# A top-2 mixture of experts: down products moved one round behind, gathers by block, both end passes interleaved one expert apart

## The chip, the core and the metric

The kernel runs on one core of a Trainium2 chip. The metric is the device time of one execution in microseconds (us); lower is better. Engines are named as in the profile: PE (TensorE), DVE (VectorE), ACT (ScalarE), POOL (GpSimd), SP (SyncE, which here only issues the loads of weights).

## The reference, cut to what matters

The model is a two-layer decoder trunk on 256 tokens of 1024 features, all in float32. The first layer is attention with a convolution and a dense SwiGLU; the second is a state-space mixer followed by the mixture of experts, and the change touches only that last part:

```python
logits = hf @ router_w + router_b                  # 256 tokens, 8 experts
top_p, top_i = lax.top_k(softmax(logits), 2)       # two experts for each token, shares normed to 1
for e in range(8):                                 # hidden width 3584
    out = out + gates[:, e:e+1] * (silu(hf @ w_gate[e]) * (hf @ w_up[e])) @ w_down[e]
```

The kernel sends each expert only the tokens that chose it. Counted from the reference's routing of its own inputs, experts 0 to 7 get 34, 162, 69, 44, 6, 58, 84 and 55 tokens. In blocks of 32 that is 2, 6, 3, 2, 1, 2, 3 and 2 blocks, 21 in all.

## The kernel before, in words

Tokens of an expert are packed into blocks of 32 (`BLK`). An expert has at least `LEAST = 2` blocks, so expert 4 has a second, empty one, and there are 22 blocks. `items` holds the running number of blocks up to each expert (`upto` once an engine has loaded it into registers).

The expert weights, 352 MB, don't fit on the chip. They pass through once, in seven rounds (`ROUNDS`) of 512 hidden columns. In a round each expert has three loads of 2 MB ("pairs" of ring pieces): two with its gate and up weights (`GU = 2`) and one with its down weights (`DN = 1`); in all 7 x 8 x 3 = 168 loads. SP issues them in this order into a ring of 7 pairs (`RING = 14` pieces), to which two more come (`more`) from load `MORE_AT = 24` on. A load waits until the pair that lay in its place has been used by the last block of its expert (`gu_done`, `down_done`).

For one block in one round, the engines do this:

- POOL copies the block's gathered tokens from `hg` to `hbuf` (`load_block`, L1572).
- PE multiplies them with the gate and up weights (`gate_up`, L727: 64 recorded matmuls) into PSUM bank 0.
- ACT takes the silu of the gate half (L991), DVE multiplies it with the up half (`gate_hid`, L1034, 128x128) and turns it into `hidT` (`turn_hid`, L1441).
- PE multiplies `hidT` with the down weights (`e_down`, L736: 32 recorded matmuls) into bank 1.
- DVE adds that to the block's sum in `acc` (`keep`, L1445 in the first round, then L1034, 128x256).

`e_down` runs one block late: PE does `gate_up` of block j, then `e_down` of block j-1. In the last round a `scatter` (L745: 16 recorded matmuls) follows for block j-2; it adds the finished block, weighted by its gates, to the output in PSUM banks 4 to 7. It reads `accb` (`keep_last`, which adds the last part to the block's sum) and `gtb` (`gate_rows`, three DVE operations). Each has one buffer only.

Before the first round and between its experts stand seven `gather`s (L707) of 128 places (four blocks) each: 32 recorded matmuls of 128x128, whose result ACT copies to `hg` (L811, 128x1024). PE runs nothing else while it waits for that copy and for `hbuf`. `spread_turn` makes the rows that `gate_rows` compares with. `spin` is a run of matmuls whose result nobody reads.

Of the kernel before, what the change touches and what calls it, by code (L numbers as in the profile page):

```python
# [34 lines left out]
LEAST = 2  # L35
SLOT = 128
UPTO = [min(8 * (e + 1), 14 + 2 * e) if e else 8 for e in range(EXPERTS)]
MOST = UPTO[-1]
GATHERS = MOST * BLK // SLOT
GATHERED = [-(-n * BLK // SLOT) for n in UPTO]  # L40
GATHER_AT = [range(GATHERED[e - 1] if e else 0, GATHERED[e]) for e in range(EXPERTS)]
# [3 lines left out]
assert T <= 8 * BLK and MOST == 2 * T // BLK + LEAST * (EXPERTS - 2)  # L45
# [13 lines left out]
MORE, MORE_AT = 2, EXPERTS * STEP  # L59
# [6 lines left out]
C_EPS, C_QUAD = 1153, 1154  # L66
C_THR, C_E1, C_E32, C_SID = 1155, 1161, 1169, 1185
# [68 lines left out]

def pair_plan():

    plan, last, queue = [], {}, list(range(RING // 2))
    for n in range(PAIRS):  # L140
        if n < RING // 2:
            s = n
        elif MORE_AT <= n < MORE_AT + MORE:
            s = RING // 2 + n - MORE_AT
            queue.append(s)
        else:
            s = queue.pop(0)
            queue.append(s)
        plan.append((s, last.get(s)))
        last[s] = n  # L150
    return plan


PAIR_PLAN = pair_plan()
# [5 lines left out]
def trunk_kernel(nc, xt_in, pos_in, cols_in, consts_in, ssm_in, dense_in, expert_in, ssm_scr, out):  # L160
    ctx = ExitStack()
    with ctx:
# [9 lines left out]
        arena = sb("arena", MOST * 256 + MORE * 2 * PIECE + 1612 + MOST * 256)  # L172
# [4 lines left out]
        extra = arena[:, MOST * 256 + MORE * 2 * PIECE:MOST * 256 + MORE * 2 * PIECE + 1612]  # L177
        acc = arena[:, MOST * 256 + MORE * 2 * PIECE + 1612:]
        ssm_par, bb, pows, phasor = acc[:, 0:2048], acc[:, 2048:3072], acc[:, 3072:4096], acc[:, 4096:6144]
# [66 lines left out]
        hg = arena[:, 0:MOST * 256]  # L246
        h_tm, sel, places, spread = more[:, 0:2048], more[:, 2048:3840], more[:, 3840:4736], more[:, 4736:5760]

        o = 0

        def take(n):
            nonlocal o
            o += n
            assert o <= 1612
            return extra[:, o - n:o]

        hbuf, hidT, reps = take(256), take(SLOT), take(1024)
        e_act_b, e_hid_b = stat[:, 0:SLOT], stat[:, SLOT:2 * SLOT]
        gtmp, accb, gtb = consts[:, 0:256], consts[:, 496:752], consts[:, 752:1008]
        r = [take(16) for _ in range(7)]  # L260
        r2 = [take(2) for _ in range(8)]
        over, nbs = take(48), [take(8) for _ in range(3)]
# [42 lines left out]
        (pick_exp, pos_ready, items_ready, places_ready, sel_ready,) = [sem(n) for n in "pick_exp pos_ready items_ready places_ready sel_ready".split()]  # L305
        (e_gather, hg_ready, spread_ready, spread_psum, reps_ready, more_full0, more_full1) = [sem(n) for n in "e_gather hg_ready spread_ready spread_psum reps_ready more_full0 more_full1".split()]
# [8 lines left out]
        def expert_at(rnd, e):  # L315

            return (rnd * EXPERTS + e) * STEP
# [22 lines left out]
        def blocks_upto(eng):  # L340

            return [eng.value_load(items[0:1, e:e + 1], min_val=LEAST * (e + 1), max_val=UPTO[e]) for e in range(EXPERTS)]

# [4 lines left out]
        def _(sp):  # L348
# [25 lines left out]
            for n in range(RING // 2, PAIRS):  # L374
                prior = PAIR_PLAN[n][1]
                if prior is None:
                    sp.wait_ge(e_gather, GATHERS)
                    sp.wait_ge(spread_psum, 1)
                else:
                    step, k = divmod(prior, STEP)  # L380
                    rnd, e = divmod(step, EXPERTS)
                    sp.wait_ge(gu_done if k < GU else down_done, upto[e] + upto[-1] * rnd)
# [7 lines left out]
        def _(pe):  # L390
# [308 lines left out]
            def gather(g):  # L699

                pe.wait_ge(sel_ready, g + 1)
                if g >= 2:
                    pe.wait_ge(hg_ready, g - 1)
                bank = 6 - 2 * (g % 2)
                for c in range(NC):
                    for tt in range(2):
                        mm = pe.matmul(PS[:, bank + c // 4, (c % 4) * SLOT:(c % 4 + 1) * SLOT],  # L707
                                       h_tm[:, tt * D + c * P:tt * D + (c + 1) * P],
                                       sel[:, tt * MOST * BLK + g * SLOT:tt * MOST * BLK + (g + 1) * SLOT], start=(tt == 0), stop=(tt == 1))
                mm.then_inc(e_gather, 1)  # L710

            def spread_turn():

                pe.wait_ge(spread_ready, 1)
                pe.wait_ge(hg_ready, 4)
# [4 lines left out]
            def gate_up(at, fresh):  # L720

                for c in range(NC):
                    if fresh and c % 4 == 0:
                        pe.wait_ge(*pair_full(at + c // 4))
# [6 lines left out]
            def e_down(at):  # L731

                for ch in range(4):
                    w = pair_slot(at + GU)[:, ch * D:(ch + 1) * D]
# [5 lines left out]
            def scatter(first=False, last=False):  # L740

                for h in range(2):
                    for q in range(4):
                        rows = slice(BLK * q, BLK * q + BLK)
                        mm = pe.matmul(PS[:, 4 + q, h * T:(h + 1) * T], accb[rows, h * P:(h + 1) * P], gtb[rows, :],  # L745
                                       start=(first and h == 0), stop=last, skip_group_check=True)
# [8 lines left out]
            for rnd in range(ROUNDS):  # L755
                if rnd == ROUNDS - 1:
# [3 lines left out]
                for e in range(EXPERTS):  # L760
                    at = expert_at(rnd, e)
                    if rnd == 0 and e:
                        for g in GATHER_AT[e]:
                            gather(g)
                        if e == 3:
                            spread_turn()
                    if rnd == 0 and e == 0:
                        pe.wait_ge(hbuf_ready, 1)
                        gate_up(at, True)
                    else:  # L770
                        first = upto[-1] * rnd + upto[e - 1] if e else upto[-1] * rnd
                        pe.wait_ge(hbuf_ready, first + 1)
                        pe.wait_ge(e_hid, first)
                        gate_up(at, True)
                        pe.wait_ge(hidT_ready, first)
                        pe.wait_ge(acc_done, first)
                        e_down(at - STEP)
                        if e and rnd == ROUNDS - 1:
                            pe.wait_ge(gt_ready, upto[e - 1])
                            scatter()  # L780
                    pe.wait_ge(*pair_full(at + GU))
                    with pe.Fori(upto[e - 1] + 1 if e else 1, upto[e]) as j:
                        pe.wait_ge(hbuf_ready, j + upto[-1] * rnd + 1)
                        pe.wait_ge(e_hid, j + upto[-1] * rnd)
                        gate_up(at, False)
                        pe.wait_ge(hidT_ready, j + upto[-1] * rnd)
                        pe.wait_ge(acc_done, j + upto[-1] * rnd)
                        e_down(at)
                        if rnd == ROUNDS - 1:
                            pe.wait_ge(gt_ready, j)  # L790
                            scatter()
# [902 lines left out]
```

## Time and profile before

| what | us |
|---|---|
| median of three runs (lowest to highest) | 1532.46 (1532.3 to 1536.86) |
| the profiled execution | 1535.29 |
| its span, first to last instruction | 1533.5 |
| first `gate_up` begins | 629.01 |
| last `scatter` begins | 1514.59 |

The span is what the rows below are measured in; 1.8 us lie outside it. The profiled execution is 2.8 us above the median. A matmul group that the timeline merges has a start and a busy time; the busy time includes the drain of the last matmul, so that the next group begins a little before it ends (a `gate_up` in a running stream is busy for 3.64 to 3.66 us and the next group begins 3.45 us after it). The chain of work shows the 3.45 us. What stands in brackets behind a row is the idle time before it and what ended it.

### The profile page before, as it was taken

The numbers are of one execution on the slowest core, as the hardware profiler recorded it, in microseconds if no ns is written. First come the engines' busy times: TensorE is split into PE (matmuls) and PEld (weight loads), VectorE is DVE, ScalarE is ACT, GpSimd is POOL, SyncE is SP. The second block draws the span as 40 slices with busy tenths as digits, with TensorE's granted clock in tenths as the row PEclk, the third lists the DMA queues.
The fourth block names the chain that finished last, engine by engine and source line by source line (L and its number), as shares of the span: only waits on it lengthen the run. The fifth ranks groups of instructions, "written<-read, shape, count | busy, mean of one in ns | idle before, by whom it ended". The sixth has DMA issues, their size and how long they took to land.

```text
span 1533.5 us, 44915 instructions
## 1 busy us (share of the span) xinstructions
PE 1450.9 (95%) x19976; PEld 1098.9 (72%) x19976; DVE 370.9 (24%) x1026; ACT 160.1 (10%) x382; POOL 137.7 (9%) x230
## 2 busy tenths in 40 slices
PE   5998999999999898899999989989999989999997
PEld 4886888888887787666667767767767767765554
DVE  2715240220112713211111111111111111123334
ACT  3003111111011313100000000000000000000001
POOL 0000042140400000000000000000000000000000
PEclk9999999999999999999999999999999999999998
DMA  9948496657518507448999999999999999999960
GB/s 389 422 149 311 183 362 242 247 192 278 217 56 356 222 10 306 180 165 364 426 426 408 426 426 421 426 427 408 426 427 421 421 426 419 415 425 380 373 280 29
DMA packets 44203, 493.92 MB, mean 322 GB/s; under 512 B 4896, under 2 KB 5152, under 8 KB 5792
## 3 DMA queue, kind: packets, MB, share of 16 engines
q1 hardware_dynamic: 41040, 475.02, 75.5%
q10 hardware_dynamic: 3024, 16.73, 2.7%
q8 instruction: 126, 2.06, 0.5%
q14 instruction: 13, 0.11, 0.0%
HBM read 478.10 MB, written 13.63 MB: 321 GB/s over the span
## 4 chain that ended last, share of the span: by engine, by line
PE 82%; DMA 12%; DVE 3%; issue 1%; ACT 1%; POOLq 0%; SPq 0%; POOL 0%; DVEq 0%
PE PS L727 30%; PE PS L434 20%; PE PS L736 14%; DMA ring<-in_expert_stream 8%; PE PS L588 5%; PE PS L418 2%; DMA arena<-in_expert_stream 2%; DMA ring<-in_dense_stream 2%; PE PS L745 2%; PE PS L707 1%; PE PS L408 1%; PE PS L425 1%; DVE arena L1034 1%; PE PS L558 1%; PE PS L638 1%
## 5 line engine op out<-in xcount | busy, mean ns | idle before, releaser
L727 PE MATMUL PS<-ring,arena 128*32 128x256 f32 x7040 | 405.2, 381 | 24.3 <-DMA ring<-in_expert_stream 12.9
L727 PEld LDWEIGHTS PS<-ring,arena 128*32 128x32 f32 x7040 | 257.0, 110 | 150.7 <-issue 18.1
L434 PE MATMUL PS<-arena,ring 128*128 128x256 f32 x1408 | 316.0, 385 | 5.0 <-ACT arena L837 2.7
L434 PEld LDWEIGHTS PS<-arena,ring 128*128 128x128 f32 x1408 | 270.1, 193 | 46.3 <-issue 4.2
L736 PE MATMUL PS<-ring,arena 128*32 128x256 f32 x4928 | 298.8, 381 | 0.8 <-DVE consts L1034 0.8
L736 PEld LDWEIGHTS PS<-ring,arena 128*32 128x32 f32 x4928 | 184.3, 111 | 85.3 <-issue 4.0
L727 PE MATMUL PS<-arena 128*32 128x256 f32 x2816 | 163.0, 382 | 7.6 <-DMA arena<-in_expert_stream 4.9
L1034 DVE TENSOR_TENSOR stat<-stat,PS 128x128 f32<-128x128 f32 x154 | 44.4, 288 | 506.4 <-ACT stat L991 506.4
L1034 DVE TENSOR_TENSOR arena<-arena,PS 128x256 f32 (+1 forms) x123 | 55.3, 450 | 381.4 <-PE PS L434 241.7
L727 PEld LDWEIGHTS PS<-arena 128*32 128x32 f32 x2816 | 106.7, 110 | 55.1 <-issue 6.5
L1572 POOL COPY arena<-arena 128x256 f32 x153 | 61.3, 401 | 811.3 <-PE PS L727 762.7
L991 ACT ACTIVATE stat<-PS 128x128 f32<-128x128 f32 x154 | 42.9, 278 | 800.2 <-PE PS L727 800.2
L811 ACT ACTIVATE arena<-PS 128x512 f32<-128x512 f32 (+4 forms) x92 | 49.0, 545 | 292.4 <-PE PS L418 73.5
L588 PE MATMUL PS<-arena,ring 128*128 128x256 f32 x352 | 78.5, 381 | 0.0
L588 PEld LDWEIGHTS PS<-arena,ring 128*128 128x128 f32 x352 | 66.2, 190 | 9.6 <-issue 1.0
L418 PE MATMUL PS<-ring,arena 128*32 128x128 f32 x1536 | 52.1, 292 | 14.8 <-DMA consts<-in_consts 10.7
L1034 DVE TENSOR_TENSOR arena<-arena 128x32 f32<-128x32 f32 (+9 forms) x158 | 61.1, 412 | 9.4 <-ACT arena L811 4.9
L418 PEld LDWEIGHTS PS<-ring,arena 128*32 128x32 f32 x1536 | 44.1, 117 | 22.9 <-DMA consts<-in_consts 10.7
L1441 DVE STREAM_TRANSPOSE arena<-stat 128x128 f32<-128x128 f32 x154 | 47.0, 305 | 23.7 <-PE PS L736 23.7
L745 PE MATMUL PS<-consts 32*128 32x256 f32 x384 | 28.3, 410 | 1.9 <-DVE consts L1034 1.9
L707 PEld LDWEIGHTS PS<-arena 128*128 128x128 f32 x224 | 25.5, 192 | 1.7 <-issue 1.6
L745 PEld LDWEIGHTS PS<-consts 32*128 32x128 f32 x384 | 17.8, 188 | 12.4 <-issue 11.8
(182 smaller groups left out, 651.1 us busy)
## 6 DMA issues: line engine op xcount, KB each, us to landing
ring<-in_expert_stream SPq DMA_DIRECT2D x136, 2048.0 KB, 19.1
ring<-in_dense_stream SPq DMA_DIRECT2D x105, 1024.0 KB, 7.6
arena<-in_expert_stream SPq DMA_DIRECT2D x32, 2048.0 KB, 22.8
ssm_scratch<-arena ACTq DMA_DIRECT2D x12, 1024.0 KB, 5.0
ring<-ssm_scratch SPq DMA_DIRECT2D x12, 1024.0 KB, 16.9
arena<-in_xt ACTq DMA_DIRECT2D x1, 1024.0 KB, 13.9
arena<-in_ssm_small ACTq DMA_DIRECT2D x1, 1024.0 KB, 9.7
out_t<-arena ACTq DMA_DIRECT2D x4, 256.0 KB, 2.6
```

Of the source, the lines that this page charges most:

```text
L418: mm = pe.matmul(to[32 * q:32 * q + 32], cond[:, 32 * (4 * h + c):32 * (4 * h + c) + 32], w[:, c, q, :], start=(h == 0 and c == 0), stop=( ...
L434: mm = pe.matmul(PS[:, bank, j * T:(j + 1) * T], w[:, c, j * P:(j + 1) * P], moving[:, c, :], start=(c == 0), stop=(c == NC - 1))
L588: mm = pe.matmul(PS[:, 4 + n // 2, (n % 2) * T:(n % 2 + 1) * T], w[:, j * D + n * P:j * D + (n + 1) * P], f_hid[:, (f % 2) * 512 + j * T:( ...
L707: mm = pe.matmul(PS[:, bank + c // 4, (c % 4) * SLOT:(c % 4 + 1) * SLOT], h_tm[:, tt * D + c * P:tt * D + (c + 1) * P], sel[:, tt * MOST * ...
L727: mm = pe.matmul(PS[32 * q:32 * q + 32, 0, 0:256], hbuf[:, c * BLK:(c + 1) * BLK], w[:, q * 256:(q + 1) * 256], start=(c == 0), stop=(c == ...
L736: mm = pe.matmul(PS[32 * q:32 * q + 32, 1, 0:256], hidT[:, ch * BLK:(ch + 1) * BLK], w[:, q * 256:(q + 1) * 256], start=(ch == 0), stop=(c ...
L745: mm = pe.matmul(PS[:, 4 + q, h * T:(h + 1) * T], accb[rows, h * P:(h + 1) * P], gtb[rows, :], start=(first and h == 0), stop=last, skip_g ...
L811: return act.activation(out_ap, in_ap, ACT.Copy)
L991: return act.activation(e_act_b, PS[:, 0, 0:SLOT], ACT.Silu)
L1034: return dve.tensor_tensor(o_, a, b, op)
L1441: return dve.transpose(hidT, e_hid_b)
L1572: return pool.tensor_copy(hbuf, hg[:, bass.ds(j * 256, 256)])
```

## The change

The down products of round r-1 are done in the steps of round r: a "both" step of an expert does, block by block, `gate_up` of round r and `e_down` of round r-1. So there are eight rounds of steps: a "first" one without `e_down`, six "both" ones, and a "last" one with `e_down` and `scatter` only. "First" steps are interleaved with the "both" steps of round 1, one expert apart, and "last" steps with the "both" steps of round 6. The loads come in the order of use. All hidden blocks are kept (`hid_all`), and DVE copies a block before it turns it. A `gather` now makes one block of 32 (16 recorded matmuls of the shape of `gate_up`'s) in place of `e_down` in the "first" steps, for the block two ahead (`AHEAD = 2`); DVE turns and copies it and makes the next block's selection. `LEAST` becomes 1, so that expert 4 has one block. The two more pairs come into use from load 41 on. `spin(9, 3)` becomes `spin(5, 3)`, and PE loads its eight registers before the first `gather` and not after the second. DVE loads eight registers and not one.

```diff
-LEAST = 2
+LEAST = 1
+AHEAD = 2
-MORE, MORE_AT = 2, EXPERTS * STEP
+MORE, MORE_AT = 2, 41
+def expert_steps():
+    steps = []
+    for e in range(EXPERTS + 1):
+        if e < EXPERTS:
+            steps.append(("first", 0, e))
+        if e:
+            steps.append(("both", 1, e - 1))
+    steps += [("both", rnd, e) for rnd in range(2, ROUNDS - 1) for e in range(EXPERTS)]
+    for e in range(EXPERTS + 1):
+        if e < EXPERTS:
+            steps.append(("both", ROUNDS - 1, e))
+        if e:
+            steps.append(("last", ROUNDS, e - 1))
+    return steps
+def pair_order():
+    order = []
+    for kind, rnd, e in EXPERT_STEPS:
+        if kind != "last":
+            order += [("gu", rnd, e, k) for k in range(GU)]
+        if kind != "first":
+            order += [("dn", rnd - 1, e, 0)]
+    return order
...
             for n in range(RING // 2, PAIRS):
                 prior = PAIR_PLAN[n][1]
...
+                    kind, rnd, e, _ = PAIR_ORDER[prior]
+                    if kind == "gu":
+                        sp.wait_ge(gu_done, upto[e] + gate_ups_ahead(upto, rnd, e) + 1)
+                    else:
+                        sp.wait_ge(down_done, upto[e] + downs_ahead(upto, rnd, e))
                 load_pair(n)
...
+            def gather(pick, bank):
+                for tt in range(2):
+                    for q in range(4):
+                        mm = pe.matmul(PS[32 * q:32 * q + 32, bank, 0:256], pick[:, tt * BLK:(tt + 1) * BLK],
+                                       h_tm[:, tt * D + q * 256:tt * D + (q + 1) * 256], start=(tt == 0), stop=(tt == 1))
+                mm.then_inc(e_gather, 1)
...
-            spin(9, 3)
-            pe.wait_ge(htm_ready, 4)
-            gather(0)
-            gather(1)
+            spin(5, 3)
             pe.wait_ge(items_ready, 1)
             upto = blocks_upto(pe)
+            pe.wait_ge(htm_ready, 4)
+            for b in range(AHEAD):
+                pe.wait_ge(sel_ready, b + 1)
+                gather(picks[b], 2 + b)
+            for kind, rnd, e in EXPERT_STEPS:
+                ups, downs = gate_ups_ahead(upto, rnd, e), downs_ahead(upto, rnd - 1, e)
+                if kind == "last" and e == 0:
+                    pe.wait_ge(part_zeroed, 1)
+                    pe.wait_ge(reps_ready, 1)
+                    scatter(first=True)
+                pe.wait_ge(*pair_full(dn_at(rnd - 1, e) if kind == "last" else gu_at(rnd, e)))
+                with pe.Fori(upto[e - 1] if e else 0, upto[e]) as j:
+                    if kind != "last":
+                        pe.wait_ge(hbuf_ready, j + ups + 1)
+                        pe.wait_ge(e_hid, j + ups + 1)
+                        gate_up(gu_at(rnd, e))
+                    if kind == "first":
+                        pe.wait_ge(sel_ready, j + AHEAD + 1)
+                        pe.wait_ge(hg_ready, j + AHEAD)
+                        gather(picks[0], 2)
+                    else:
+                        pe.wait_ge(*pair_full(dn_at(rnd - 1, e)))
+                        pe.wait_ge(hidT_ready, j + downs + 1)
+                        pe.wait_ge(acc_done, j + downs + 1)
+                        e_down(dn_at(rnd - 1, e))
+                    if kind == "last":
+                        pe.wait_ge(gt_ready, j + 1)
+                        pe.wait_ge(acc_done, j + downs + 2)
+                        scatter()
+                if kind == "first" and e == 0:
+                    spread_turn()
...
             # DVE
+            def turn_hid(j, m):
+                dve.tensor_copy(hid_back_b, hid_block(j)).then_inc(hid_back, 1)
+                dve.wait_ge(hid_back, m)
+                dve.transpose(hidT, hid_back_b).then_inc(hidT_ready, 1)
+            for kind, rnd, e in EXPERT_STEPS:
...
+                with dve.Fori(upto[e - 1] if e else 0, upto[e]) as j:
+                    if kind != "first":
+                        turn_hid(j, j + downs + 1)
+                    if kind != "last":
+                        dve.wait_ge(silu_ready, j + ups + 1)
+                        if kind == "both":
+                            dve.wait_ge(hidT_ready, j + downs + 1)
+                        gate_hid(j).then_inc(e_hid, 1)
+                    if kind == "first":
+                        dve.wait_ge(e_gather, j + AHEAD + 1)
+                        dve.transpose(gathered, PS[:, 2, 0:256]).then_inc(gather_turned, 1)
+                        dve.wait_ge(gather_turned, j + 1)
+                        dve.tensor_copy(wide_block(hg, j + AHEAD), gathered).then_inc(hg_ready, 1)
+                        picked(picks[0], places[:, bass.ds((j + AHEAD + 1) * BLK, BLK)], j + AHEAD + 2).then_inc(sel_ready, 1)
+                    if kind == "both":
+                        dve.wait_ge(down_done, j + downs + 1)
+                        keep(wide_block(acc, j), rnd - 1).then_inc(acc_done, 1)
+                    if kind == "last":
                         dve.wait_ge(e_scat, j + 1)
+                        gate_rows(j)
+                        dve.wait_ge(down_done, j + downs + 1)
+                        keep_last(j)
```

ACT's seven copies of gathered tokens go; its silu loop stays, and the copy of `reps` comes after the 21st silu. The host lays out the gate and up weights in the rows that the new gather gives, and the stream in the new order; each load is as large as before.

## Rows read from the trace of the kernel before

**Rows 1.** The page: span, and DMA share and throughput in 40 slices.
```profile
span 1533.5 us, 44915 instructions
...
DMA  9948496657518507448999999999999999999960
GB/s 389 422 149 311 183 362 242 247 192 278 217 56 356 222 10 306 180 165 364 426 426 408 426 426 421 426 427 408 426 427 421 421 426 419 415 425 380 373 280 29
```

**Rows 2.** Windows of the expert stage: engines' busy us, granted clock, DMA share, GB/s.
```profile
1000.00:1100.00 100.00, 96.00 (x1745) 68.32 (x1741) 16.76 (x54) 5.02 (x18) 7.20 (x18) 0.98 1.00 420
...
1400.00:1480.00 80.00, 80.00 (x1408) 46.85 (x1408) 28.49 (x76) 3.35 (x12) 4.81 (x12) 1.00 0.91 378
```

**Rows 3.** Timeline of PE where it waits for weights, rounds 3 and 6.
```profile
1022.49 2.95 PE L727 MATMUL PS<-ring,arena 128*32 128x256 f32 x32 [2.57 <-DMA ring<-in_expert_stream]
...
1382.14 1.93 PE L727 MATMUL PS<-ring,arena 128*32 128x256 f32 x32 [1.89 <-DMA ring<-in_expert_stream]
```

**Rows 4.** The chain in order of time: start us, us, what; rounds 0 and 6.
```profile
653.40 3.45 PE PS L727 x64
656.86 1.73 PE PS L736 x32
658.58 3.45 PE PS L727 x64
...
1393.79 3.59 PE PS L727 x64
1400.18 3.59 PE PS L727 x64
```

**Rows 5.** Timeline, first blocks of the stage: start us, busy us, engine, line.
```profile
611.73 6.76 PE L425 MATMUL PS<-consts 128*128 128x256 f32 x18
...
621.50 1.65 DVE L1428 TENSOR_SCALAR arena<-consts,arena 128x128 f32<-128x128 f32 x8
...
629.01 3.66 PE L727 MATMUL PS<-ring,arena 128*32 128x256 f32 x64 [3.38 <-issue]
...
633.47 3.66 PE L727 MATMUL PS<-ring,arena 128*32 128x256 f32 x64 [0.80 <-DVE stat L1034]
...
637.18 2.06 SPq L366 DMA_DIRECT2D ring<-in_expert_stream  x2
```

**Rows 6.** Windows at the start of the stage (columns as in rows 2).
```profile
612.00:616.00 4.00, 4.00 (x10) 3.19 (x10) 3.58 (x18) 0.00 (x0) 0.00 (x0) 0.50 0.99 418
616.00:620.00 4.00, 4.00 (x25) 3.58 (x24) 3.86 (x17) 0.00 (x0) 0.00 (x0) 0.87 0.89 381
```

**Rows 7.** All loads of expert weights: microseconds from issue to landing.
```profile
DMA to landing us min/median/max: 7.5/19.3/35.9
```

**Rows 8.** Windows of 10 us around one release of a ring place in round 3.
```profile
1050.00:1060.00 10.00, 10.00 (x192) 7.30 (x188) 1.86 (x6) 0.56 (x2) 0.80 (x2) 1.00 0.95 392
1060.00:1070.00 10.00, 10.00 (x192) 7.27 (x185) 1.72 (x6) 0.56 (x2) 0.80 (x2) 1.00 0.97 395
```

**Rows 9.** SP's issue of the loads after that release.
```profile
1052.10 0.80 SPq L366 DMA_DIRECT2D ring<-in_expert_stream  x2
```

**Rows 10.** Timeline of the last blocks: PE and DVE.
```profile
1501.33 1.15 PE L745 MATMUL PS<-consts 32*128 32x256 f32 x16
...
1502.40 3.66 PE L727 MATMUL PS<-ring,arena 128*32 128x256 f32 x64
...
1509.63 1.93 PE L736 MATMUL PS<-ring,arena 128*32 128x256 f32 x32 [0.77 <-DVE consts L1034]
...
1514.59 1.97 PE L745 MATMUL PS<-consts 32*128 32x256 f32 x16 [1.95 <-DVE consts L1034]
```

**Rows 11.** Groups by shape, 640 to 1517 us: busy us, mean ns | idle before.
```profile
L1034 DVE TENSOR_TENSOR arena<-arena,PS 128x256 f32 x110 | 46.4, 422 | 139.8 <-PE PS L736 139.8
L1441 DVE STREAM_TRANSPOSE arena<-stat 128x128 f32<-128x128 f32 x152 | 46.4, 305 | 23.7 <-PE PS L736 23.7
...
L717 PE MATMUL PS<-consts,arena 128*128 128x128 f32 x8 | 1.1, 280 | 0.0
```

More of the change, by code:

```diff
@@ L244, in trunk_kernel @@
         sig = ust
-        hg = arena[:, 0:MOST * 256]
-        h_tm, sel, places, spread = more[:, 0:2048], more[:, 2048:3840], more[:, 3840:4736], more[:, 4736:5760]
-        o = 0
+        hg = arena[:, 0:(MOST + AHEAD) * 256]
+        h_tm, picks, spread = more[:, 0:2048], [more[:, 2048 + 64 * i:2112 + 64 * i] for i in range(2)], more[:, 2176:3200]
+        places = more[:, 4608:4608 + 7 * P]
+        hbuf, reps = extra[:, 0:256], extra[:, 256:1280]
+        e_act_b, hidT = stat[:, 0:SLOT], stat[:, SLOT:2 * SLOT]
+        gtmp, accb, gtb = consts[:, 0:256], consts[:, 496:752], consts[:, 752:1008]
+        gathered, hid_back_b = accb, iota
+        o = 256
         def take(n):
@@ L253, in take @@
             o += n
[L254 to L259, printed above, removed]
+            assert o <= C_ONE or C_SEL <= o - n < o <= C_ALL
+            return consts[:, o - n:o]
         r = [take(16) for _ in range(7)]
+        o = C_SEL
         r2 = [take(2) for _ in range(8)]
[L262 removed]
+        over, nbs = take(56), [take(8) for _ in range(3)]
         slot_of = [take(2) for _ in range(2)]
@@ L738, in e_down, with scatter @@
                 mm.then_inc(down_done, 1)
-            def scatter(first=False, last=False):
+            def scatter(first=False):
                 for h in range(2):
@@ L745, in scatter @@
                         mm = pe.matmul(PS[:, 4 + q, h * T:(h + 1) * T], accb[rows, h * P:(h + 1) * P], gtb[rows, :],
-                                       start=(first and h == 0), stop=last, skip_group_check=True)
+                                       start=(first and h == 0), stop=False, skip_group_check=True)
                 mm.then_inc(e_scat, 1)
-            spin(9, 3)
-            pe.wait_ge(htm_ready, 4)
-            gather(0)
-            gather(1)
+            spin(5, 3)
             pe.wait_ge(items_ready, 1)
             upto = blocks_upto(pe)
-            for rnd in range(ROUNDS):
-                if rnd == ROUNDS - 1:
+            pe.wait_ge(htm_ready, 4)
[5 more added lines that the diff above has]
+                if kind == "last" and e == 0:
                     pe.wait_ge(part_zeroed, 1)
@@ L759, in _ @@
                     scatter(first=True)
[L760 to L769, printed above, removed]
-                    else:
[L771 to L791, printed above, removed]
```

221 lines of the change are left out of this document (85 added, 136 removed).

## The prediction

> **What bounds the kernel now.** First the page's slices: from the 21st on, DMA stands at 9 and moves 415 to 427 GB/s until shortly before the end; before that it is uneven [rows 1]. The windows say the same of round 3: DMA share 1.00, PE busy 96 of 100 us [rows 2]. Two full engines: which one waits? In the timeline PE stops in the middle of expert 1's first `gate_up` and waits for weights, 2.57 us in round 3 and still 1.89 us in round 6 [rows 3]. The first landing is that of load 77, the second that of load 149, so a load takes (1382.14 - 1022.49) / 72 = 4.995 us, and a round of 24 loads 119.9 us. PE's own work is 3.45 + 1.73 = 5.18 us per block [rows 4], 114.0 us for 22 blocks. So until load 149 the stream of weights sets the time, and PE has 5.9 us a round to spare. After it PE sets the time: a block of the last round takes 6.39 us [rows 4], DMA share falls to 0.91 [rows 2], and the last `scatter` of a block begins at 1514.59 and is busy 1.97 us, to 1516.56 [rows 10]. The output of the kernel follows, 17 us that the change leaves alone.
>
> So three things count: when the stream begins to flow without a break, its pace, and how much PE work is left once the last load that PE waits for has landed.
>
> **Block count.** One block fewer saves PE 5.18 us a round, 36.3 us in seven. In rounds that wait for the stream this only lengthens PE's wait. It counts in the end alone.
>
> **The start.** `spin` has 18 instructions in 6.76 us from 611.73 on [rows 5]; ten take 3.76, to 615.5. PE's register loads, after which the first `gate_up` had stood idle 3.38 us [rows 5], now come here: 618.9. Two gathers follow. Each is 16 instructions of `gate_up`'s shape, a quarter of 3.45 = 0.86 us; but the granted clock is 0.50 here (1.2 of 2.4 GHz), and rose near 617 only because `spin` ran through [rows 6], so I take twice that: 622.5 with the drain. The first `gate_up`, partly at the low clock, ends near 627.0 (3.66 to 7.3 us). DVE meanwhile turns the second gather (128x256, estimated 0.44 from 0.305 for half of it [rows 11]), makes the eight spread rows (1.65 us [rows 5]) and loads eight registers (as PE's, 3.4 to 3.5 us): 628.2. Its product with the up half waits behind these, and PE for the product: second `gate_up` from 628.6 to 632.3. Full clock gives 630.6; the low clock throughout 634.2. Before, it was 633.47 to 637.13 [rows 5].
>
> From there to the first release that the stream needs without a break, PE's order is: a gather 0.86, the eight transposes of `spread_turn` 1.0 (busy 1.1 [rows 11], less the drain), expert 1 "first" 6 x (3.45 + 0.86) = 25.9, expert 0 "both" 2 x 5.18 = 10.4, expert 2 "first" 3 x 4.31 = 12.9, expert 1 "both" to its last `gate_up` 5 x 5.18 + 3.45 = 29.4: 712.7. I count nothing for waits inside these blocks: `gate_up` to the next `gate_up` through silu and product took 0.80 us of idle PE [rows 5], under the gather's 0.86; behind PE's wait for `hg_ready` and `sel_ready` stand the gather and all later blocks, but DVE has 3.45 us for turning, copying and four small selections (0.44 + 0.42 + under 1 us). That margin is thin; a rival below.
>
> Load 17 takes the place freed at 712.7 and lands 7.5 us later, the least that a load took [rows 7]: 720.2. Before, load 17 stood at 1022.49 - 60 x 4.995 = 722.8, counted back. So the stream gains 2.6 us. The gathers of before, with PE's waits for ACT's copies, also lay ahead of load 17; what their removal gives, expert 1 takes back, since its six blocks now pass PE twice ahead of load 17, in "first" and in "both".
>
> **The middle.** Same loads, same size, same number: pace 4.995. Two smaller effects. Where a release comes late the pace dips, to 392 and 395 GB/s in two windows of a round [rows 8], after expert 1's release at 1052.10 [rows 9], 29.6 us behind the landing of its gate and up weights. Now its first block waits for the down load behind these (5.0 us), then 1.93 + 4 x 5.18 + 3.45: 31.1 us. Four rounds x 1.5 us is at most 6; I take 2, since most places are filled earlier. The two pairs that come at load 41 and not at 24 find the stream already flowing: 0, at worst one more dip. SP's queue holds the down load of an expert behind its gate and up loads as before. DVE's copy ahead of each turn (estimated 0.2 to 0.3, from the turn of the same shape [rows 11]) lies under `gate_up`'s 3.45.
>
> **The end.** The load that PE last waits for is the same as before, expert 1's second in round 6, but it is now number 141: 1382.14 - 8 x 4.995 - 2.6 + 2 = 1341.6. The down load behind it lands at 1346.6. From there PE has no more waits for weights, since its work for an expert is longer than 4 loads. It does:
>
> - `e_down` of that block 1.93, and 18 blocks x 5.18 = 93.2: to 1441.8.
> - The first `scatter`, 1.07 (1501.33 to 1502.40 [rows 10]).
> - 21 "last" blocks. Here `scatter` needs `keep_last` of the same block, which needs `e_down`; PE has nothing else to issue. `e_down` is busy 1.91; the way from PE through one DVE addition back to PE cost 0.77 [rows 10]; `scatter` 1.07: 3.75 each, 78.8. `gate_rows`, three operations of 128x256 on DVE, 1.3 us at 0.42 [rows 11], fits under `e_down`. Before, the same work of a block took 6.39 - 3.45 = 2.94 and never waited.
> - Entering "last" from "both", `e_down` has no `gate_up` ahead of it: 0.5 us for `keep` [rows 11] and its signals, 0.75 for copy, turn and theirs, 1.25 six times, 0.2 once behind the first `scatter`: 7.7.
> - Low clock after the long wait at load 141: a half `gate_up` took 2.95 us and not 1.93 in round 3 [rows 3]; the wait now is longer, so 1.5.
>
> 1441.8 + 1.07 + 78.8 + 7.7 + 1.5 = 1530.8 against 1516.56: 14.2 us later. On the profiled execution's 1535.29 that gives 1549.5, on the median 1546.7. The sense of it: down work of 21 blocks moves from where the stream hides it to behind the stream, and 0.77 us of each block lies open.
>
> **A rule against the change.** After 1.89 us of idle PE the half `gate_up` took 1.93, after 2.57 us 2.95 [rows 3]: waits of 0.77 us should leave the clock full. The Trainium skill, in "TensorE: Matmul & The Clock Gate", section "A second HAM failure mode: psum-queue depth-cycling", says that PE idling briefly but often between groups of matmuls makes its clock swing between the two levels. No run here shows such a series of short waits. By the row the "last" blocks cost 78.8 us; by the rule at worst 59 us more (third rival).
>
> **Rivals.**
>
> - *The stream gets faster.* Its place is expert 1's release, which would stop holding loads back. For it: windows without dips show 426 to 428 GB/s, 2.097 MB / 427 = 4.91 us a load; expert 4 is shorter. Over 124 loads 10.5 us less, and my 2 go: 1546.7 - 12.5 = 1534.2, no change. Against it: the release comes 1.5 us later.
> - *PE was the bound, so the block count pays.* For it: PE is busy 96 of 100 us [rows 2]. 36.3 us less on the forecast: 1510.4, faster. It decides if no wait for weights is left in rounds 2 to 5. Against it: [rows 3], and load 141 would have to land 38 us sooner than the pace allows.
> - *The clock falls in the "last" steps.* 21 x (1.73 + 1.07) = 59 more: 1605.5.
> - *"First" blocks wait.* The margin of 0.06 us is gone and each of the 11 blocks ahead of load 17 waits about 1 us (all of DVE's 1.8 us in the open would be 20): 1557.7.
>
> **Numbers.** Forecast 62%, faster stream 16%, PE the bound 10%, clock 5%, waiting "first" blocks 7%. 0.3%, 4.6 us, is about what a measurement tells from no change. So faster 0.10, same 0.16, slower 0.74. The forecast's own range is 1538 to 1556: start -1.7 to +1.9, dips -2 to +4, the 0.77 us from 0.6 to 0.9, entries +-2, each added up partly. The range reaches from the faster stream to the first-block rival, 1533 to 1559; the PE rival, the clock and a part of the waits stay out.
>
> **What would show it.** Right: waits of PE for weights longer in the middle rounds, about 11 us a round (119.9 - 21 x 5.18); the landing of load 141 near 1342; no such wait later; in the end "last" blocks 3.75 us apart, each with a gap of about 0.8 us ahead of `scatter` put down to DVE; the last load landed some 60 us before the end. Wrong: a stream with a round under 118.5 us; "first" blocks more than 4.4 us apart; a "last" block near 2.9 (the wait is covered) or near 6 us (clock); a first `gate_up` before 619 or after 624.

## The result and the profile after

The changed kernel took 1551.12 us (median of 4 runs, 1546.29 to 1553.84), the kernel before beside it 1533.13 us (4 runs, 1532.3 to 1536.86). The ratio is 1.0109 with a 95% interval of 1.0078 to 1.0141: slower, by about 17 us. The forecast was 1546.7 us, the range 1533 to 1559. The profiled execution took 1549.79 us; its span is 14.5 us longer than that of before, where the sum had said 14.2.

The page of the changed kernel, as in [rows 1]: span, DMA share and throughput in 40 slices, and the shares of the chain.

```profile
span 1548.0 us, 44877 instructions
...
DMA  9948495666529417295999999999999999996960
GB/s 389 421 146 319 170 374 219 249 222 264 191 82 381 164 55 326 112 378 244 426 427 427 426 386 428 427 384 428 428 407 427 427 408 428 426 397 255 387 265 28
...
PE 74%; DMA 20%; DVE 4%; issue 1%; DVEq 0%; ACT 0%; SPq 0%
```

The same line of the kernel before:

```profile
PE 82%; DMA 12%; DVE 3%; issue 1%; ACT 1%; POOLq 0%; SPq 0%; POOL 0%; DVEq 0%
```

From the 21st slice to the 35th the stream runs much as before, near 427 GB/s, with two slices of 384 and 386 and two of 407 and 408, where before had two of 408 at the lowest. On the chain (the work that ended last, followed back) DMA has 20% and not 12%, since PE waits for weights more. None of this is a loss of 15 us; the timeline of the end shows that one. This is PE around the last wait for weights, then PE and DVE in "last" blocks (start us, busy us, engine, line, operation, instructions, and the idle time before with what ended it). It answers to [rows 3, 10].

```profile
940.63 2.49 PE L784 MATMUL PS<-arena,stat 128*32 128x256 f32 x32 [2.49 <-DMA arena<-in_expert_stream]
...
1303.23 3.25 PE L784 MATMUL PS<-arena,stat 128*32 128x256 f32 x32 [3.20 <-DMA arena<-in_expert_stream]
...
1332.63 1.93 PE L784 MATMUL PS<-ring,stat 128*32 128x256 f32 x32 [1.60 <-DMA ring<-in_expert_stream]
...
1342.18 1.93 PE L775 MATMUL PS<-arena 128*32 128x256 f32 x32 [0.71 <-DMA arena<-in_expert_stream]
1347.32 2.98 PE L784 MATMUL PS<-arena,stat 128*32 128x256 f32 x32 [3.21 <-DMA arena<-in_expert_stream]
1350.00 2.67 PE L775 MATMUL PS<-ring,arena 128*32 128x256 f32 x32
...
1402.83 1.93 PE L784 MATMUL PS<-ring,stat 128*32 128x256 f32 x32 [1.59 <-DVE stat L1467]
...
1404.96 0.42 DVE L1046 TENSOR_TENSOR consts<-arena,PS 128x256 f32<-128x256 f32 x1 [0.93 <-PE PS L784]
...
1405.43 1.15 PE L793 MATMUL PS<-consts 32*128 32x256 f32 x16 [0.67 <-DVE consts L1046]
...
1409.11 1.15 PE L793 MATMUL PS<-consts 32*128 32x256 f32 x16 [0.66 <-DVE consts L1046]
...
1530.57 1.15 PE L793 MATMUL PS<-consts 32*128 32x256 f32 x16 [0.66 <-DVE consts L1046]
```

Read it from the top. The rows at 940.63 and 1303.23 are the same wait, three rounds apart: 120.87 us a round, against 119.9 before, and each round still has PE waiting. The four waits from 1303.23 on are those of the last such round, 8.7 us together. Load 141 lands at 1342.18, the down load behind it at 1347.32; these are the last. Then comes the pattern that is new: `e_down` 1.93, one addition of 0.42 on DVE, and `scatter` 0.67 us late. Two `scatter`s are 3.68 us apart. The whole end is a row of such blocks with "both" blocks between. PE's waits in sum over the stage say the same (us in total, times, longest):

```profile
PE PS L784 <- DMA ring<-in_expert_stream: 26.2, 10, 4.4
PE PS L784 <- DMA arena<-in_expert_stream: 17.4, 6, 3.7
PE PS L793 <- DVE consts L1046: 14.0, 21, 0.7
PE PS L784 <- DVE stat L1467: 8.0, 7, 1.6
PE PS L775 <- DMA ring<-in_expert_stream: 7.0, 8, 3.0
```

The waits for weights lie where the stream sets the time. The 14.0 us ahead of `scatter` and the 8.0 us ahead of the first `e_down` of seven "last" experts lie behind the last load that PE waits for, where nothing covers them.

### The profile page after: what moved, and what is told of

Read it like the earlier page. It is cut to its first block, busy times and chain, and to the rows that moved or that the text cites. A ratio compares the mean times of both kernels' runs of the same rounds, so it can differ in the third digit from the quotient of the medians.

```text
span 1548.0 us, 44877 instructions
## 1 busy us (share of the span) xinstructions
PE 1421.7 (92%) x19408; PEld 1063.6 (69%) x19408; DVE 437.2 (28%) x1261; ACT 176.5 (11%) x388; POOL 135.7 (9%) x223
## 4 chain that ended last, share of the span: by engine, by line
PE 74%; DMA 20%; DVE 4%; issue 1%; DVEq 0%; ACT 0%; SPq 0%
PE PS L775 23%; PE PS L488 20%; PE PS L784 14%; DMA ring<-in_expert_stream 12%; DMA arena<-in_expert_stream 7%; PE PS L642 5%; PE PS L472 2%; DMA ring<-in_dense_stream 2%; PE PS L793 2%; PE PS L479 1%; PE PS L757 1%; PE PS L462 1%; PE PS L692 1%; PE PS L612 1%; DVE arena L1046 1%
## 5 line engine op out<-in xcount | busy, mean ns | idle before, releaser
L775 PE MATMUL PS<-ring,arena 128*32 128x256 f32 x8224 | 483.0, 383 | 10.2 <-DMA ring<-in_expert_stream 7.0
L775 PEld LDWEIGHTS PS<-ring,arena 128*32 128x32 f32 x8224 | 311.8, 111 | 158.1 <-issue 14.7
L784 PE MATMUL PS<-ring,stat 128*32 128x256 f32 x3360 | 206.2, 384 | 31.7 <-DMA ring<-in_expert_stream 26.2
L784 PEld LDWEIGHTS PS<-ring,stat 128*32 128x32 f32 x3360 | 123.0, 111 | 96.2 <-issue 36.0
L784 PE MATMUL PS<-arena,stat 128*32 128x256 f32 x1344 | 87.0, 400 | 19.8 <-DMA arena<-in_expert_stream 17.4
L784 PEld LDWEIGHTS PS<-arena,stat 128*32 128x32 f32 x1344 | 51.2, 114 | 46.8 <-issue 24.1
L775 PE MATMUL PS<-arena 128*32 128x256 f32 x1184 | 71.5, 379 | 1.7 <-DMA arena<-in_expert_stream 1.7
L1046 DVE TENSOR_TENSOR arena<-arena 128x32 f32<-128x32 f32 (+7 forms) x150 | 61.7, 437 | 8.9 <-ACT arena L841 4.9
L775 PEld LDWEIGHTS PS<-arena 128*32 128x32 f32 x1184 | 43.9, 110 | 22.4 <-DMA arena<-in_expert_stream 3.4
L472 PEld LDWEIGHTS PS<-ring,arena 128*32 128x32 f32 x1536 | 43.4, 115 | 21.1 <-DMA consts<-in_consts 10.4
L1467 DVE STREAM_TRANSPOSE stat<-consts 128x128 f32<-128x128 f32 x147 | 45.9, 312 | 5.3 <-DVE consts L1465 0.3
```

Source lines behind the costliest of these rows:

```text
L472: mm = pe.matmul(to[32 * q:32 * q + 32], cond[:, 32 * (4 * h + c):32 * (4 * h + c) + 32], w[:, c, q, :], start=(h == 0 and c == 0), stop=( ...
L775: mm = pe.matmul(PS[32 * q:32 * q + 32, 0, 0:256], hbuf[:, c * BLK:(c + 1) * BLK], w[:, q * 256:(q + 1) * 256], start=(c == 0), stop=(c == ...
L784: mm = pe.matmul(PS[32 * q:32 * q + 32, 1, 0:256], hidT[:, ch * BLK:(ch + 1) * BLK], w[:, q * 256:(q + 1) * 256], start=(ch == 0), stop=(c ...
L1046: return dve.tensor_tensor(o_, a, b, op)
L1467: dve.transpose(hidT, hid_back_b).then_inc(hidT_ready, 1)
```

## The experiments

Eight kernels ran in two batches, each beside the kernel before (1534.66 us, median of 15 runs, and 1535.36 us, median of 12). Their ratios are to it. The first batch held before_21, after_light, after_nowait and after_last_apart, the second the other four; the changed kernel itself ran again in the second.

**after_again**, the changed kernel unchanged.

> The changed kernel itself, as the measure for the runs beside it: 1549 to 1553. Its rounds in the middle, where two runs of the same code took 120.9 and 122.1 us, show how far the stream's pace alone moves a run.

1552.79 us (1549.68 to 1558.61, 5 runs), ratio 1.0119 [1.0097, 1.0141].

**before_21**, the block count alone: the kernel before with 21 blocks and nothing else. PE's loop over the further blocks of expert 4 is left out by hand, so this kernel fits these inputs only.

```
-LEAST = 2
+LEAST = 1
...
-        over, nbs = take(48), [take(8) for _ in range(3)]
+        over, nbs = take(56), [take(8) for _ in range(3)]
...
+                    if e == 4:
+                        continue
```

> The kernel of before with 21 blocks: expert 4 has one block, its second one, which was empty, goes in all seven rounds (PE's loop for the further blocks of expert 4 is left out by hand, which suits these inputs). Theory of the prediction: until load 149 the stream of weights sets the time, so only the block in the last round counts: 6.4 us less, 1526 to 1528, and PE's wait for weights in each middle round grows by about 5 us. Rival, PE was the bound: 7 x 5.2 = 36 us less, about 1497.

1528.48 us (1524.86 to 1532.39, 6 runs), ratio 0.9953 [0.9935, 0.9972]: 6 to 7 us less. Leaving the block out saves what it cost in the last round, and next to nothing in the other six; the rival's 36 us fall. Where those six went is seen in PE's waits for weights over the stage, 640 us to its end (us in total, times, longest), here and then in the kernel before:

```profile
PE PS L727 <- DMA ring<-in_expert_stream: 40.3, 27, 2.9
PE PS L727 <- DMA arena<-in_expert_stream: 9.8, 5, 4.0
```

```profile
PE PS L727 <- DMA ring<-in_expert_stream: 15.5, 11, 2.6
PE PS L727 <- DMA arena<-in_expert_stream: 4.9, 2, 2.5
```

29.7 us of what PE saved became waiting. So the changed kernel, which has 21 blocks too, begins with a credit of about 7 us, and its reordering costs about 24 us (1.0119 / 0.9953 = 1.0167 or, with the first ratio, 1.0157).

The two profiles show where those lie. This is load 149 landing in before_21:

```profile
1382.36 1.93 PE L727 MATMUL PS<-ring,arena 128*32 128x256 f32 x32 [1.17 <-DMA ring<-in_expert_stream]
```

In the changed kernel the same weights are load 141 and land 40.2 us earlier, at 1342.18. From there to the end of the span it takes 205.8 us, before_21 143.4 (its span is 1525.8 us): 62.4 us more, and 22.2 us of that are the whole difference of the spans. So in these two executions nothing of it lies ahead of this load. An estimate of the 62.4: 20 more `e_down`s of 1.73 and one more `scatter` 35.7, the two gaps above 22.0, the wait for the down load 3.2, and 1.7 for the matmuls behind that wait, which ran at the lower clock (2.98 and 2.67 us and not 1.93 each); smaller terms of either sign are left out. The moved down products cost less than the eight loads give back. What costs is the waits.

**after_light**, to see whether PE is the bound in the middle: three quarters of the matmuls of `e_down` are left out in rounds 2 to 4, 82 us of PE's work (the output lacks that part of the down products).

```
-            def e_down(at):
+            def e_down(at, parts=4):
...
-                for ch in range(4):
+                for ch in range(parts):
...
-                        e_down(dn_at(rnd - 1, e))
+                        e_down(dn_at(rnd - 1, e), 1 if kind == "both" and 2 <= rnd <= 4 else 4)
```

> The changed kernel with three quarters of e_down's matmuls left out in rounds 2 to 4 (24 of 32 recorded ones of each of 63 blocks; the output is not the reference's): 82 us less of PE work, no load less. Theory: the stream sets the time there, so at most its dips go: 72 loads x 0.08 us, 0 to 6 us less. Rival, PE sets it: 50 to 82 us less, about 1470 to 1500.

1544.41 us (1543.85 to 1545.42, 4 runs), ratio 1.0058 [1.0039, 1.0076]: by the medians 7 us less for 82 us of work, a little more than the 0 to 6 expected. The window of 100 us in round 3, of the changed kernel and then of this one (us; busy time and instructions of PE, PEld, DVE, ACT, POOL; granted clock, DMA share, GB/s), as in [rows 2]:

```profile
1000.00:1100.00 100.00, 95.25 (x1731) 68.20 (x1724) 22.06 (x72) 5.02 (x18) 7.23 (x18) 0.98 0.98 411
```

```profile
1000.00:1100.00 100.00, 77.41 (x1263) 46.19 (x1252) 20.76 (x69) 4.99 (x18) 7.25 (x18) 0.95 1.01 427
```

PE busy falls from 95 to 77 us, and the stream goes from 411 to 427 GB/s, no further. So the rounds are bound by the stream. Of the 82 us, 27 came back as PE's waits for weights (52.3 us in sum in the changed kernel, all places taken together, 79.6 here) and 18 as waits for DVE's product. What PE's lighter work gives back is that places come free earlier and the stream dips less, in this window not at all; the rival of a faster stream named a gain that is there, but not one that the change brings.

**after_spin45**, the start alone: `spin` has 90 instructions and not 10 ahead of the first `gate_up`.

```
-            spin(5, 3)
+            spin(45, 3)
```

> The changed kernel with 80 more recorded spin matmuls ahead of the first gather, so that the stage begins later (about 15 us by the added matmuls, about 12 by the second gate_up, since the gathers then run at full clock and DVE's register loads are done by then). Theory: PE's order up to the release at expert 1 sets when the stream flows, so the delay of the second gate_up goes to the end whole: 10 to 13 us more. Rival, the stream's empty stretches early take it up: under 3 us more.

1566.31 us (1565.88 to 1571.32, 5 runs), ratio 1.0208 [1.0186, 1.0229], 13.5 us above after_again. PE's timeline at both places:

```profile
608.27 22.58 PE L479 MATMUL PS<-consts 128*128 128x256 f32 x90
...
634.53 3.66 PE L775 MATMUL PS<-ring,arena 128*32 128x256 f32 x64 [0.28 <-POOL arena L1590]
...
1363.81 2.44 PE L784 MATMUL PS<-arena,stat 128*32 128x256 f32 x32 [3.18 <-DMA arena<-in_expert_stream]
```

The first `gate_up` is 16.1 us later than in the changed kernel (618.41), the last down load PE waits for 16.5 us later (1347.32 there). Of the time, 13.5 us came out at the end, where 10 to 13 were expected; the rival, under 3 us, falls. (Against after_again's profile the same two places are 16.8 and 14.9 us later; executions differ by that much.) The second `gate_up` was 16 us later too (640.80 and not 624.73), where I had expected 12. A delay of the start is paid in full or nearly so, though PE waits for the stream in between.

**after_nowait**, the gap ahead of `scatter` alone: `scatter` does not wait for its own block's addition and scatters what `accb` held (the output lacks the experts' part).

```
-                        pe.wait_ge(acc_done, j + downs + 2)
...
-                        keep_last(j)
+                        keep(wide_block(acc, j), rnd - 1).then_inc(acc_done, 1)
```

> The changed kernel with one wait gone: in the last steps the finished block is added up in its own place and scatter reads accb without it, so scatter does not wait for that addition; the output lacks the experts' part. Theory: the end is PE's own, the open wait of 0.67 us per block goes; the turn of the next hidden block (keep 0.42, copy 0.23, turn 0.31 and signals, 1.36 behind e_down against a scatter of 1.07) becomes the limit, so last blocks come 3.0 to 3.1 us apart and not 3.68: 12 to 14 us less, about 1538. Rival, the last load or the stream sets the end: no change, 1551.

1540.92 us (1535.07 to 1546.39, 10 runs), ratio 1.0042 [1.0026, 1.0057]: about 10 us less than the changed kernel. PE in two "last" blocks:

```profile
1483.26 1.93 PE L784 MATMUL PS<-ring,stat 128*32 128x256 f32 x32 [1.21 <-DVE stat L1466]
1485.12 1.15 PE L793 MATMUL PS<-consts 32*128 32x256 f32 x16
1486.45 1.93 PE L784 MATMUL PS<-ring,stat 128*32 128x256 f32 x32 [0.18 <-DVE stat L1466]
```

The blocks are 3.19 us apart where they were 3.68. The gap of 0.67 went, and in most blocks 0.18 of it came back as a wait for the turned rows, since DVE is now what `e_down` waits for. In sum 14.0 us of waits went, and the waits of `e_down` for DVE grew from 8.0 to 10.3: 11.7 us, against about 10 measured (12 against after_again of the other batch) and 12 to 14 expected.

**after_last_apart**, the entries alone: all "both" steps of round 6, then all "last" steps, so that PE enters "last" once; the counts of blocks ahead follow the new order.

```
-    steps += [("both", rnd, e) for rnd in range(2, ROUNDS - 1) for e in range(EXPERTS)]
-    for e in range(EXPERTS + 1):
-        if e < EXPERTS:
-            steps.append(("both", ROUNDS - 1, e))
-        if e:
-            steps.append(("last", ROUNDS, e - 1))
+    steps += [("both", rnd, e) for rnd in range(2, ROUNDS) for e in range(EXPERTS)]
+    steps += [("last", ROUNDS, e) for e in range(EXPERTS)]
...
```

> The changed kernel with the last pass not interleaved: all both steps of round 6, then all last steps. Theory: the entries from a both into a last step, where e_down stands without a gate_up ahead of it (1.2 to 1.6 us, seven of them), shrink to one: 7 to 9 us less; the loads in their new order may take 2 us back: about 1545. Rival, interleaving keeps the ring emptying and the stream at its pace at the end: without it 5 to 10 us more, about 1558.

1549.09 us (1544.0 to 1552.8, 6 runs), ratio 1.0085 [1.0065, 1.0105]: 2 to 5 us less, and the intervals overlap; not settled by its time. Its timeline of PE shows what it lost, and PE's waits in sum what it gained:

```profile
1353.40 1.93 PE L776 MATMUL PS<-arena,stat 128*32 128x256 f32 x32 [2.50 <-DMA arena<-in_expert_stream]
...
1429.27 1.93 PE L776 MATMUL PS<-ring,stat 128*32 128x256 f32 x32 [3.15 <-DMA ring<-in_expert_stream]
```

```profile
PE PS L776 <- DVE stat L1459: 0.2, 1, 0.2
```

The 8.0 us of entries shrink to 0.2, but PE, which now goes through round 6 without "last" blocks between, catches up with the stream and waits 3.15 us at 1429.27. The stream of this execution was also slower: the down load behind load 141 lands at 1353.40, 6.1 us after that of the changed kernel, with the same steps up to there. From that landing on it was the faster one, as the comparison behind the last run shows.

**after_first_apart**, the other end alone: eight "first" steps, then all "both" steps of round 1.

```
-    for e in range(EXPERTS + 1):
-        if e < EXPERTS:
-            steps.append(("first", 0, e))
-        if e:
-            steps.append(("both", 1, e - 1))
-    steps += [("both", rnd, e) for rnd in range(2, ROUNDS - 1) for e in range(EXPERTS)]
+    steps += [("first", 0, e) for e in range(EXPERTS)]
+    steps += [("both", rnd, e) for rnd in range(1, ROUNDS - 1) for e in range(EXPERTS)]
...
```

> The changed kernel with the first pass not interleaved: eight first steps, then all both steps of round 1. Theory: what counts is when the stream begins to flow without a break; apart, expert 1 holds its places once for six short blocks and later once for six long ones, so the early break is shorter and a later one comes: 0 to 5 us less. Rival, the interleaving keeps the stream fed early: without it 5 to 15 us more.

1549.8 us (1544.03 to 1554.54, 6 runs), ratio 1.0084 [1.0061, 1.0107]: 3 us less than after_again, which is not clear of nothing. It does not cost 5 to 15 us; that rival falls.

**after_late_apart**, a remedy: "last" apart as above, and `scatter` one block late. The block is added up in place, and DVE copies it and makes its `gate_rows` during the `e_down` of the next one.

```
...
-                        pe.wait_ge(acc_done, j + downs + 2)
+                        pe.wait_ge(accb_ready, j + 1)
...
+                        dve.wait_ge(acc_done, j + downs + 1)
+                        dve.tensor_copy(accb, wide_block(acc_before, j)).then_inc(accb_ready, 1)
...
-                        keep_last(j)
+                        keep(wide_block(acc, j), rnd - 1).then_inc(acc_done, 1)
...
```

> The changed kernel with the last pass apart and scatter one block late in it: a finished block is added up in its own place and copied to accb while PE does the next e_down, so scatter no longer waits for it (one more scatter at the end, of a block of zeros at the start). The output is the reference's. Theory: the tail was PE's open waits; last blocks come 3.1 to 3.2 us apart and not 3.68, and the entries are gone: 17 to 20 us less than the changed kernel, 1532 to 1535, still above the kernel of before with 21 blocks. Rival, the last pass is bound otherwise (the down loads, DVE): last blocks stay above 3.6 and the time above 1545.

1541.73 us (1540.71 to 1543.4, 7 runs), ratio 1.0040 [1.0025, 1.0055]: 11 us less than after_again, 6 to 9 short of what was expected. PE's timeline, with the waits that were left:

```profile
1427.62 3.14 PE L777 MATMUL PS<-ring,stat 128*32 128x256 f32 x32 [3.19 <-DMA ring<-in_expert_stream]
...
1483.56 1.15 PE L786 MATMUL PS<-consts 32*128 32x256 f32 x16
...
1486.73 1.15 PE L786 MATMUL PS<-consts 32*128 32x256 f32 x16
...
1521.69 1.15 PE L786 MATMUL PS<-consts 32*128 32x256 f32 x16 [1.90 <-DVE consts L1042]
```

The blocks came to 3.17 us (1486.73 - 1483.56), as meant. What was missed is the new wait for weights, 3.19 us, as in after_last_apart, with a slow `e_down` behind it (3.14 and not 1.93). The one `scatter` more at the end had been named but not priced: it begins 3.05 us after the one before it, 1.90 of them idle. And 2.8 us of waits for the turned rows came, in 15 short ones. The reordering cost 24 us and the two gaps are 22; closing both should have brought the kernel near before_21, and brought it half way.

**Behind the landing alone.** How early the stream brings the down load behind load 141 differs by several us between executions of the same steps; what follows does not depend on it. PE at that landing in after_again, after_nowait and after_late_apart (those of the changed kernel and of after_last_apart stand above):

```profile
1348.90 1.93 PE L784 MATMUL PS<-arena,stat 128*32 128x256 f32 x32 [2.64 <-DMA arena<-in_expert_stream]
```

```profile
1346.30 1.93 PE L784 MATMUL PS<-arena,stat 128*32 128x256 f32 x32 [2.70 <-DMA arena<-in_expert_stream]
```

```profile
1351.21 1.93 PE L777 MATMUL PS<-arena,stat 128*32 128x256 f32 x32 [2.70 <-DMA arena<-in_expert_stream]
```

Their spans are 1547.9, 1533.3 and 1539.1 us, that of after_last_apart 1546.8. So from the landing to the end the changed kernel takes 200.7 us in its first profile and 199.0 in after_again; the 1.7 between them is the slow `e_down` and the slow half `gate_up` behind it. after_nowait takes 187.0, 12.0 less than after_again; after_last_apart 193.4, 5.6 less, with its new wait of 3.15 us inside; after_late_apart 187.9, 11.1 less. Each gap cost most of what it measures, and each of these runs brought new waits of its own.

The version that beats both kernels is before_21, by 0.5% over before, and it is the one that moves nothing.

## Why the prediction was right

The mechanism is the one forecast: the stream sets the middle, the work behind its last load sets the end, and the reordering puts more there. Term by term:

- **Start.** The stage itself began 3.5 us earlier: `spin` at 608.22, where [rows 5] have 611.73. In six of the seven other profiles of changed code it lies between 607.46 and 609.46, in after_first_apart's at 612.93. Whether the change or the execution does this no run tells. With 3.5 us added, the forecast of the first steps held: the second `gate_up` ended at 628.4 + 3.5 = 631.9, forecast 632.3. By the letter the first `gate_up`, at 618.41, is another sign of being wrong ("before 619"); with the 3.5 it is at 621.9, where I had 622.5.

```profile
608.22 4.61 PE L479 MATMUL PS<-consts 128*128 128x256 f32 x10
614.95 3.22 PE L757 MATMUL PS<-arena 128*32 128x256 f32 x32 [2.12 <-issue]
618.41 3.66 PE L775 MATMUL PS<-ring,arena 128*32 128x256 f32 x64 [0.24 <-DVEq L1444]
...
624.73 3.66 PE L775 MATMUL PS<-ring,arena 128*32 128x256 f32 x64 [1.79 <-DVE arena L1046]
```

- **"First" blocks, mis-sized.** I counted 4.31 us and no wait; they are 4.58 apart, past the 4.4 that I had named as a sign of being wrong. The rival of waiting blocks came true at a quarter of its price. The timeline of one block shows it. From the start of the gather at 647.41 to the next `gate_up` at 648.54 are 1.13 us, not 0.86. The gather is done issuing, but silu begins at 647.68, the product on DVE ends at 648.40, and `gate_up` follows 0.14 later: this way is longer than the gather, where I had worked out 0.06 us of margin. Nine such blocks lie between the second `gate_up` and the first release: 0.27 x 9 = 2.4 us.

```profile
643.96 3.66 PE L775 MATMUL PS<-ring,arena 128*32 128x256 f32 x64
...
647.41 1.07 PE L757 MATMUL PS<-arena 128*32 128x256 f32 x16
647.68 0.28 ACT L1014 ACTIVATE stat<-PS 128x128 f32<-128x128 f32 x1 [3.00 <-PE PS L775]
...
648.11 0.29 DVE L1046 TENSOR_TENSOR arena<-stat,PS 128x128 f32 x1 [2.43 <-ACT stat L1014]
```

- **First release.** Load 17 was issued when the place came free, at 711.43 (below); 714.9 with the 3.5, forecast 712.7. DMA stood at 0 GB/s in the window from 700 to 710, so this issue is what the stream was waiting for. Off by 2.2 us, the blocks above.

```profile
711.43 2.06 SPq L418 DMA_DIRECT2D ring<-in_expert_stream  x3
```

- **The middle, mis-sized.** I allowed 2 us in all for dips. It was about 1 us a round (120.87 against 119.9), some 4 us. The windows show their kind (columns as above): they lie around expert 1's releases, as in [rows 8], and two are deeper, 305 and 311 GB/s where those were 392 and 395. In the changed kernel's timelines these two releases came 33.5 and 33.8 us behind the landing of the second load (980.01 to 1013.47, 857.83 to 891.58), with a late down load and a slow `e_down` in between, and these rounds took 121.5 and 121.8 us. In the next round the release came 31.3 us behind it (1102.32 to 1133.61), where I had counted 31.1; in that round and the one after, the deepest windows at the release were 381 and 388, and the rounds took 119.8 and 120.1. (My reading of [rows 1] was also a little too even: two of those slices have 408 GB/s, not 415 or more.)

```profile
700.00:710.00 10.00, 10.00 (x192) 7.28 (x188) 2.50 (x8) 3.12 (x4) 0.80 (x2) 1.00 0.00 0
890.00:900.00 10.00, 10.00 (x195) 6.32 (x188) 2.47 (x8) 0.55 (x2) 0.80 (x2) 1.00 0.82 311
...
1010.00:1020.00 10.00, 10.00 (x192) 7.32 (x188) 2.46 (x8) 0.56 (x2) 0.80 (x2) 1.00 0.80 305
...
1490.00:1500.00 10.00, 7.77 (x136) 4.03 (x124) 4.86 (x14) 0.28 (x1) 0.41 (x1) 1.00 0.46 196
...
1520.00:1530.00 10.00, 8.58 (x144) 4.54 (x136) 5.90 (x16) 0.00 (x0) 0.00 (x0) 1.00 0.01 2
```

- **Load 141.** 1342.18, forecast 1341.6. This hit is partly luck: the two misses above, about 4 us together, were paid by the 3.5 us at the start. The median of the runs is 4.4 us above the forecast. PE's waits for weights were longer, as forecast, but 7.4 to 8.9 us a round in rounds 3 to 6 and not 11; part of the rest went into matmuls at the lower clock behind them.
- **The end.** No wait for weights after 1347.32, and the last load landed near 1495 (DMA share 0.46 in that window), 53 us before the end of the span; forecast some 60. From the down load's landing to the end of the last `scatter` 184.3 us (1347.32 to 1530.57 and 1.07), forecast 184.2. "Last" blocks 3.68 us apart, forecast 3.75; the open gap 0.67, forecast 0.77; entries 8.0, forecast 7.7; the lower clock after the long wait, forecast 1.5, cost 1.7 (the next groups begin 2.68 and 2.46 us after the rows at 1347.32 and 1350.00, and not 1.73). That the sum meets the 184.3 to 0.1 us is luck in part, since the "last" blocks took 1.5 us less in all. The end is the part that was forecast best, and it is where the change loses its time.
- **The sense of it, half right.** I wrote that down work moves behind the stream and that 0.77 us of each block lies open. The second is the loss. The first is paid back: in the sum itself load 141 lands 40 us ahead of what was load 149, and 35.7 us of PE's work come in exchange.
- **The clock.** The granted clock is 1.00 in the last two windows, its upper level, as in every window of 10 us from 1400 to 1530, though PE idles 0.67 us in every 3.68. The third rival falls. The swing that the Trainium skill ("TensorE: Matmul & The Clock Gate", "A second HAM failure mode: psum-queue depth-cycling") describes does not appear in these blocks.
- **The other rivals.** PE as the bound: falls by before_21 and after_light. The faster stream: the pace got slower.

What stays open: the reordering costs about 24 us over before_21, and the two gaps, 14.0 and 8.0 us, are as large. Behind the landing, closing the first gave 12.0 us and closing the second 5.6, with a new wait for weights inside. That no gap would be left if both were closed without new waits is argued and not shown: the kernel that closed both gained 11.1 us there. And why the down load behind load 141 landed 4 to 6 us later in the two kernels with "last" apart than in the first profile of the changed kernel is open; with one profile each it may be the spread of the executions.

## What to carry to other kernels

Find out first which stretches the stream paces and which an engine paces: work taken out of the first kind returned next to nothing (7 us for 82), and a block or a gap behind the last load cost nearly what it measures (6 to 7 us for the block, 12 for the 14 us of gap). But look also at where the last load moves to: here it came eight loads earlier, and that paid for the work put behind it. A step that leaves one engine only a product and the sum of that same product has the whole round trip through the other engine in the open, however short (0.67 us, 21 times); give it something else to issue in between. And a delay ahead of the point where the stream begins to flow came out nearly whole at the end (13.5 of 16 us), so price it like the end.

## What the hardware showed that was not expected

- The same code had a different pace from execution to execution: 120.87 us a round in the changed kernel's profile and 122.14 in after_last_apart's, whose steps are the same up to there (waits at 942.95 and 1309.37, three rounds apart). Runs of the changed kernel lie 0.5 to 0.6% apart; a few us could not be settled with five or six of them.
- The clock after an idle PE was not the same for the same wait. The `e_down` behind 3.20 us of idle took 3.25 us at 1303.23 (above), and 1.93 us here:

```profile
1107.45 1.93 PE L784 MATMUL PS<-ring,stat 128*32 128x256 f32 x32 [3.20 <-DMA ring<-in_expert_stream]
```

- In the changed kernel ACT loads its function table after silu in each of the 21 "first" blocks, 1.28 us a time, where the kernel before does not in its first pass. PE and DVE waited for none of it. From the groups by line over the whole span (busy us, mean ns):

```profile
L1014 ACT ACT_TABLE_LOAD x21 | 26.9, 1283 | 4.3 <-DVE items L1046 4.0
```
